# Low halves of 37 weight chunks on VectorE, in its per-chunk order, in a hybrid decoder layer

## The diff under test

VectorE makes the low halves 0 to 36 as well: 0 in front of the input's low halves, 1 behind them, and c+2 as the last operation of the loop's turn for chunk c. GpSimd makes none. One semaphore counts all low halves, so later waits lose their offset.

```diff
         def lo_split(eng, c):
-            if c < C_MERGE:
-                eng.wait_ge(w_lo_pool, c + 1)
-            else:
-                eng.wait_ge(w_lo_dve, c + 1 - C_MERGE)
+            eng.wait_ge(w_lo_dve, c + 1)
...
-            def lo(c):
-                s, b = c % RAW_SLOTS, c % SPLIT_SLOTS
-                n = WIDTH.get(STRAIGHT[c][0], CHUNK)
-                landed(pool, s, c // RAW_SLOTS)
-                pool.wait_ge(w_hi, c + 1)
-                pool.tensor_tensor(wl[:, b, 0:n], raw[:, s, 0:n], wh[:, b, 0:n].bitcast(F32),
-                                   ALU.subtract).then_inc(w_lo_pool, 1)
-
...
-            lo(0)
-            lo(1)
             for c in range(C_MERGE):
-                if c + 2 < C_MERGE:
-                    lo(c + 2)
                 if c == 1:
...
+            def lo(c):
+                high, low = split_weights(c)
+                n = WIDTH.get(STRAIGHT[c][0], CHUNK) if c < C_MERGE else CHUNK
+                ve.wait_ge(w_hi, c + 1)
+                ve.tensor_tensor(low[:, 0:n], raw[:, c % RAW_SLOTS, 0:n], high[:, 0:n].bitcast(F32),
+                                 ALU.subtract).then_inc(w_lo_dve, 1)
+
...
             x_scale(2)
             x_scale(3)
+            lo(0)
             ve.wait_ge(small_in, 16)
...
+            lo(1)
             distance_bias()
             near_bias()
...
                 if c in (CMP_BACK, CMP_BACK + 1):
                     for k in range(2):
                         compressed_low(ve, 2 * (c - CMP_BACK) + k)
-                if c + 2 >= C_MERGE:
-                    lo(c + 2)
+                lo(c + 2)
```

More of the change, by code:

```diff
@@ L249, in program @@
         w_hi = sem("w_hi")
-        w_lo_pool, w_lo_dve = sem("w_lo_pool"), sem("w_lo_dve")
+        w_lo_dve = sem("w_lo_dve")
         w_used = sem("w_used")
@@ L803, in _ @@
                     c = first + j
-                    sp.wait_ge(w_lo_dve, i * RAW_SLOTS + (c - RAW_SLOTS + 1 - C_MERGE))
+                    sp.wait_ge(w_lo_dve, i * RAW_SLOTS + (c - RAW_SLOTS + 1))
                     sp.dma_start(raw[:, c % RAW_SLOTS, :],
@@ L1180, in _ @@
                                         op1=ALU.subtract).then_inc(h_lo, 1)
[L1182 to L1185, removed]
             def distance_bias():
@@ L1867, in _ @@
                         te.wait_ge(w_hi, i * 4 + c + 1)
-                        te.wait_ge(w_lo_dve, i * 4 + c + 1 - C_MERGE)
+                        te.wait_ge(w_lo_dve, i * 4 + c + 1)
                         feature_major(bank[2 * f + part - 4][:, :], c % 2).then_inc(w_used, 1)
@@ L1899, in _ @@
                     te.wait_ge(w_hi, i * 4 + C_FOUT + k + 1)
-                    te.wait_ge(w_lo_dve, i * 4 + C_FOUT + k + 1 - C_MERGE)
+                    te.wait_ge(w_lo_dve, i * 4 + C_FOUT + k + 1)
                     te.wait_ge(a_hi, i * 4 + k + 1)
```

## What the kernel has to compute

```python
h = rmsnorm(x, norm_mix_pre)
(a_q, a_kc, a_vc, a_ks, a_vs, a_kw, a_vw, a_g,
 b_q, b_k, b_v, b_r, b_lr, c_q, c_k, c_v, mg) = jnp.split(h @ w_in, split_points, axis=-1)
o_a = nsa_mixer(...)      # compressed, selected and sliding-window attention, 8 heads
o_b = gla_mixer(...)      # linear attention with per-channel decay, 4 heads, chunked
o_c = moba_mixer(...)     # block attention, 8 heads
g = jax.nn.sigmoid(mg).reshape(b, s, 3, D_MODEL)
merged = g[:, :, 0] * (o_a @ w_branch_a) + g[:, :, 1] * (o_b @ w_branch_b) + g[:, :, 2] * (o_c @ w_branch_c)
x = x + rmsnorm(merged @ w_out, norm_mix_post)
h = rmsnorm(x, norm_ffn_pre)
gate, up = jnp.split(h @ w_ffn_in, 2, axis=-1)
x = x + rmsnorm((jax.nn.silu(gate) * up) @ w_ffn_out, norm_ffn_post)
```

## Baseline

| | before |
|---|---|
| median of 3 runs | 983.66 us (982.23 to 986.11) |
| profiled execution | 981.99 us, span 980.2 us |
| TensorE matmul busy | 945.7 us (96%) |
| VectorE busy | 467.2 us (48%) |
| ScalarE busy | 404.6 us (41%) |
| GpSimd busy | 195.2 us (20%) |
| low halves on GpSimd, L845 | 37 in 88.4 us, mean 2390 ns |
| low halves on VectorE, L1185 | 52 in 64.2 us, mean 1235 ns |
| granted clock of TensorE | 0.992 of full speed |

### One profiled run, no edit

How to read it: one execution, slowest core, us unless ns; L and a number is a source line. 1 busy time by engine, 2 the same in 40 slices (tenths; PEclk the granted TensorE clock), 3 DMA queues, 4 the chain that set the end, 5 groups by cost and what they waited for, 6 DMA issues and landing times.

```text
span 980.2 us, 13035 instructions
## 1 busy us (share of the span) xinstructions
PE 945.7 (96%) x4708; PEld 793.4 (81%) x4708; DVE 467.2 (48%) x874; ACT 404.6 (41%) x726; POOL 195.2 (20%) x183
## 2 busy tenths in 40 slices
PE   5999999999999999999989998999999999999996
PEld 4888888888788888888878787988888888888884
DVE  6377563362455556555567657223232323333335
ACT  4443353343456666667645344222222222323233
POOL 4442353333124324344310001000000000000000
PEclk9999999999999999999999999999999999999999
DMA  6278136312232232364275451022323222323222
GB/s 229 88 104 182 47 100 201 108 65 88 85 108 84 89 108 81 119 243 129 77 289 194 160 172 54 33 86 86 106 89 103 89 103 89 103 86 107 86 86 87
DMA packets 38030, 111.39 MB, mean 114 GB/s; under 512 B 4117, under 2 KB 8661, under 8 KB 37469
## 3 DMA queue, kind: packets, MB, share of 16 engines
q1 hardware_dynamic: 37692, 110.23, 35.2%
q10 hardware_dynamic: 288, 0.52, 0.2%
HBM read 93.93 MB, written 13.66 MB: 110 GB/s over the span
## 4 chain that ended last, share of the span: by engine, by line
PE 89%; DMA 4%; DVE 3%; ACT 2%; issue 1%; DVEq 0%; POOL 0%; SPq 0%; ACTq 0%
PE bank L1596 26%; PE bank L1598 25%; PE bank L1597 25%; DMA w_raw<-wpack 3%; PE bank L656 3%; PE bank L673 2%; PE bank L648 2%; PE bank L671 1%; PE bank L647 1%; ACT w_hi L911 1%; DMA gl_in<-gate_logits 1%; PE bank L1632 1%; DMA xs<-x_in 1%; PE bank L1612 1%; DVE x L1572 0%
## 5 line engine op out<-in xcount | busy, mean ns | idle before, releaser
L1596 PE MATMUL bank<-h_hi,w_lo 128*128 128x512 f32 (+1 forms) x680 | 269.8, 397 | 1.4 <-DVE h_lo L1178 1.4
L1597 PE MATMUL bank<-h_lo,w_hi 128*128 128x512 f32 (+1 forms) x680 | 265.8, 391 | 0.0
L1598 PE MATMUL bank<-h_hi,w_hi 128*128 128x512 f32 (+1 forms) x680 | 265.7, 391 | 0.0
L911 ACT ACTIVATE w_hi<-w_raw 128x1024 fp32r<-128x1024 f32 (+1 forms) x89 | 93.6, 1052 | 165.5 <-PE bank L1598 157.2
L1596 PEld LDWEIGHTS bank<-h_hi,w_lo 128*128 128x128 f32 (+1 forms) x680 | 127.6, 188 | 28.8 <-issue 3.5
L1598 PEld LDWEIGHTS bank<-h_hi,w_hi 128*128 128x128 f32 (+1 forms) x680 | 127.7, 188 | 28.2
L1597 PEld LDWEIGHTS bank<-h_lo,w_hi 128*128 128x128 f32 (+1 forms) x680 | 127.9, 188 | 23.6
L845 POOL TENSOR_TENSOR w_lo<-w_raw,w_hi 128x1024 fp32r<-128x1024 f32 (+1 forms) x37 | 88.4, 2390 | 136.7 <-ACT w_hi L911 136.6
L1099 ACT ACTIVATE w_hi<-w_raw 128x1024 fp32r<-128x1024 f32 x36 | 38.2, 1061 | 152.3 <-PE bank L1598 152.3
L852 POOL TENSOR_TENSOR sc<-sc,ast 128x512 f32<-128x512 f32 (+1 forms) x96 | 66.2, 721 | 136.4 <-DVE ast L562 103.0
L1185 DVE TENSOR_TENSOR w_lo<-w_raw,w_hi 128x1024 fp32r<-128x1024 f32 x52 | 64.2, 1235 | 51.5 <-ACT w_hi L911 51.2
(11 more groups left out here) (280 smaller groups left out, 1544.1 us busy)
## 6 DMA issues: line engine op xcount, KB each, us to landing
w_raw<-wpack SPq DMA_DIRECT2D x146, 512.0 KB, 3.3
gate_logits<-gl_out SPq DMA_DIRECT2D x24, 256.0 KB, 2.2
gl_in<-gate_logits SPq DMA_DIRECT2D x24, 256.0 KB, 3.7
near_bias<-near SPq DMA_DIRECT2D x1, 3072.0 KB, 33.1
xs<-x_in SPq DMA_DIRECT2D x4, 512.0 KB, 5.6
fullb<-near_bias SPq DMA_DIRECT2D x16, 128.0 KB, 2.8
ckx<-cks SPq DMA_DIRECT2D x16, 128.0 KB, 2.7
ob<-gla_out SPq DMA_DIRECT2D x2, 1024.0 KB, 6.0
```

What stands on the lines that cost most here:

```text
L911: sa.activation(split_weights(c)[0][:, 0:n], raw[:, s, 0:n], ACT.Copy).then_inc(w_hi, 1)
L1596: mm(out, ll, rh, start=start, stop=False, skip_group_check=True)
L1597: mm(out, lh, rl, start=False, stop=False, skip_group_check=True)
L1598: return mm(out, lh, rh, start=False, stop=stop, skip_group_check=True)
```

## Timing with the edit

New time over old: 1.0201, so slower.

The changed kernel takes 1003.23 us (median of 4 runs, 1000.24 to 1006.12) against 982.94 us before (981.71 to 986.11): ratio 1.0201, 95% interval 1.016 to 1.0243. It is slower by about 20 us, a little beyond the range that was forecast. The profiled execution took 1000.24 us, with a span of 998.3 us (980.2 before).

The account below looks back on a forecast made before the run. The prediction took TensorE, busy 96% of the span, to set the end. Late low halves at three places, 1.9 + 6.2 + 4.1 = 12.2 us, were to lengthen the time to 996 us, range 989 to 1002.

Parts of the forecast that it names:

- softplus step: At chunk 3, the low half behind VectorE's softplus of chunk 1 ends at 37.1, 1.9 us late.
- the compression weights: From their matmuls to the GELU, VectorE runs almost without break and takes five more low halves; loss 6.2 us.
- the compressed softmax: After chunk 27, the low half behind four VectorE multiplies ends at 209.9, 4.1 us late.
- the 2.8 supposed: At the compressed softmax, four multiplies probably slowed by GpSimd's low half would take 0.7 us each.
- the list of places: The low half fails to fit at three places: chunk 3, the compression weights, the compressed softmax.
- The sum: Lateness at the three places added up: 1.9 + 6.2 + 4.1 = 12.2 us.
- the start of the chunk behind the GELU: Before the change, that chunk started at about 148.6, from GpSimd's row at 149.49 and a split of 1.06 us.
- nothing behind the front gives it back: In attention and the feed-forward TensorE stays at 99%, so the 12.2 us lost remain.
- The counter-case: VectorE, freed of GpSimd's sharing, regains about 1.23 us per chunk; stalls 2 us, time 984 us; within 0.5%: chance 0.10.

## Afterwards

### Why the prediction was right in direction and too small in size

Weights arrive in chunks through raw buffers; for each chunk ScalarE makes a rounded high half and another engine the remainder, the low half. The change let VectorE, not GpSimd, make the low halves of the 37 chunks in front of attention (the front), each behind all that VectorE does in its turn for the chunk two earlier. The forecast was slower, 996 us (989 to 1002), from three places at which a low half comes late: 1.9 us at chunk 3 (behind a softplus step), 6.2 us at the compression weights (chunks 15 to 19, up to a GELU) and 4.1 us at chunk 28 (behind the compressed softmax), 12.2 us in all. The change measured 1003.23 against 982.94 us, about 20 us more. The sizes below are those of one profile of each kernel.

- **Main cause, shown.** Eight of the 37 low halves (3, 6, 15 to 19 and 28) stand behind work for which VectorE itself waits or which is long, and TensorE, or a load, waits for them. With these eight put earlier in VectorE's order and everything else as changed, the kernel took 985.33 us against 984.53 before (ratio 1.0015, 0.9993 to 1.0037). The engine and the amount of work were not the cost (VectorE busy 498.3 us in that kernel, 497.5 with the change); the place in the order was.
- **Right: the mechanism and two of the terms, as pauses.** The low half behind the softplus step was forecast to come 1.9 us late, and TensorE's pause measured 1.80. At the compressed softmax 4.1 us were forecast; the pause of TensorE measured 3.78 us, and the four multiplies in front took 2.49 us where they took 4.70 beside GpSimd, close to the 2.8 supposed (0.7 each).
- **Failed: the list of places.** The sum searched for chunks whose own low half is late, and so passed over low half 6, which reached its matmuls in time. That low half also frees a raw buffer. On VectorE it ended at 58.59 us (51.92 on GpSimd), and the fetch of chunk 10, the 3 MB write behind it in the queue and the load of chunk 11 beside that write were all later; the load landed at 94.35 instead of 87.88 us. ScalarE, in program order, then made a linear-attention exponential late, and TensorE waited 3.48 us for its product (1.50 before). The step is 3.62 us in the profile. With low half 6 alone put ahead of VectorE's wait, the load landed at 89.39 us, the wait disappeared, and chunk 11 ended 1.32 us behind the kernel before in place of 6.68 (whole kernel 1000.36 us). With the write alone issued six chunks later the wait disappeared too, but raw chunk 17 came late in its place, and the kernel took 1007.08 us.
- **Failed: pauses were priced at their own length.** The softmax place was sized at 4.1 us and measured 5.66. Beside the pause of 3.78 us there were 1.9 us from the granted clock, 0.51 of full speed (1.2 GHz) from 221.9 to 225.3 us, and matmuls of 0.63 us there in place of 0.39. With that low half alone put ahead of the softmax, the chunk ended 5.44 us after the one before it (11.10 with the change), the same as in the kernel before (whole kernel 1001.05 us). The linear-attention wait was followed by a half-clock stretch as well: 16 small matmuls took 3.28 us, and 1.95 with the wait gone. That the softplus step came out at its pause, 1.80 us, was in part luck: in two other profiles, whose code up to there is the same, the same pause of 1.80 us was followed by a granted clock of 0.57 and 0.66 (38 to 42 us), and that chunk lost 3.42 us.
- **Failed: the start of the chunk behind the GELU.** The term for the compression weights was sized at 6.2 us and measured 4.5. VectorE's stretch went as forecast: the low half behind the GELU ended at 161.24 us, less the 6.7 us by which everything was late already 154.6, for which 154.8 had been written. But the chunk it holds up did not start at 148.6 before; that is about the end of the chunk ahead of it (the high half that marks it starts at 148.29; the forecast's own two figures, 149.49 less 1.06, give 148.4). TensorE itself waited 1.55 us for the GELU, and the next chunk started at 150.12. TensorE's timeline in the kernel before:

```profile
149.74 0.33 PE L1773 MATMUL bank<-ghid,small 64*64 64x64 f32 x2 [1.55 <-DVE ghid L1402]
...
150.12 0.50 PE L1596 MATMUL bank<-h_hi,w_lo 128*128 128x512 f32 x1
```

- **The sum, mended, by the profiled executions:** 1.25 to the end of chunk 2, not forecast, + 1.80 + 3.62 + 4.52 + 5.66 + about 0.4 of small steps = 17.2 us at the end of the front, of 18.1 us in all. The 1.25 stayed in every kernel that was tried (0.96 to 1.20 us in the others); it is read from the traces and was not tried by itself. 0.85 of it are there before chunk 1: GpSimd, without low halves to make, clears a buffer at 11.60 us (30.95 before) beside two scalings of the input on VectorE, which took 3.05 us in all five kernels with this order and 2.43 before; and the input itself landed 0.26 us later. The other 0.40 arise at chunk 1, whose low half ended at 22.70 us and which started at 22.85. The forecast's claim that nothing behind the front gives it back holds. The profiled execution was the shortest of the four (1000.24 us); the others, at 1001.82, 1004.63 and 1006.12, have mean granted clocks of 0.986, 0.982 and 0.981 where it has 0.987, so the longer ones go with a lower granted clock; where in them it was lower is not recorded.
- **The counter-case did not come, though half of it is true.** It held that VectorE, freed of GpSimd, wins back what the low halves cost. VectorE's total rose by 30.3 us for 44.6 us of new work, so 14.3 us were won back. But 2.2 of them are the four multiplies at the softmax, which the forecast had counted already, and the pauses came all the same: VectorE's total is not what TensorE waits for. The Trainium skill, "SBUF — State Buffer", section "SBUF: two separate sides", says that VectorE operations with two inputs in SBUF and GpSimd operations that read SBUF exclude each other at a shared port pair for a whole instruction. The trace agrees: the four multiplies lost 2.2 us (4.70 against 2.49) beside a GpSimd low half of 2.40 us. GpSimd's timeline in the kernel before, beside those multiplies at 205.85 to 210.55 us:

```profile
207.00 2.40 POOL L845 TENSOR_TENSOR w_lo<-w_raw,w_hi 128x1024 fp32r<-128x1024 f32 x1 [3.05 <-ACT w_hi L911]
```

### What to carry to other kernels

An operation that another engine waits for should stand in its engine's order where its input is ready and the engine idles, not at the end of the turn to which it belongs; ahead of a wait for a third engine it cost nothing here (eight moved, the whole loss gone); behind it, it inherits that wait. List everything that an operation releases, the buffer's next load included: a low half that was in time for its matmuls cost 3.6 us through a load. And a pause of a nearly always busy TensorE should be priced as a range: its own length, and what the clock may take after it (1.80 us or 3.42 us for one and the same pause). A profile of one execution does not show which it will be the next time.

### What the runs showed of the hardware that was not expected

- After pauses of 3.48 and 3.78 us TensorE ran at about half clock, from 98.5 to 102 and from 221.9 to 225.3 us (0.58 and 0.51); with the pauses removed, those chunks ran at full pace. Shorter pauses were followed by it too, but not always: behind one of 1.80 us the clock of 38 to 42 us was 0.57 and 0.66 in two profiles and 1.00 in two others of the same code up to there. The stretch from 136.5 to 140 us (0.51) came after 4.5 us in which TensorE was busy for 3.29 us, most of it with short matmuls of 66 columns (0.22 us each), and paused 1.21 us at the longest.
- A load of 512 KB that has a median of 3.4 us to landing can take far longer beside a 3 MB write: the fetches behind the write were issued from 65.42 us, and raw chunk 11 landed at 94.35. In all six profiles the first chunk fetched behind that write landed 1.6 to 2.4 us after the write itself had landed. Issuing the write later moved the wait of 10.86 us for raw chunk 11 to one of 10.65 us for raw chunk 17.
